# Two transformer blocks on one core: weight splits held back at the end of the convolution module, and the third tile's residual sum moved ahead in the instruction order

### Which function is being tuned?

```python
def conv_module(xn, w_in, b_in, dw_w, dw_b, ln_g, ln_b, w_out):
    h = xn @ w_in + b_in
    a, gate = jnp.split(h, 2, axis=-1)
    h = a * jax.nn.sigmoid(gate)
    h = lax.conv_general_dilated(
        h, dw_w[:, None, :], window_strides=(1,), padding=[(CONV_WIDTH - 1, 0)],
        dimension_numbers=('NWC', 'WIO', 'NWC'), feature_group_count=D_CONV) + dw_b
    h = jax.nn.silu(layernorm(h, ln_g, ln_b))
    return h @ w_out

def first_block(...):
    for l in range(DEPTH):
        h = hybrid_mixer(x, ...)
        x = layer_norm(ALPHA * x + h, ln1_g[l], ln1_b[l])
        h = memory_cross_attention(x, mem, x_wq[l], x_wkv[l], x_wo[l])
        x = layer_norm(ALPHA * x + h, ln2_g[l], ln2_b[l])
        h = conv_ffn(x, f_w_up[l], f_conv_k[l], f_conv_b[l], f_w_down[l])
        x = layer_norm(ALPHA * x + h, ln3_g[l], ln3_b[l])
    return x

def second_block(...):
    for l in range(DEPTH):
        xn = rmsnorm(h, norm_mix[l])
        # layer 0: h + mixer_ab(...); layer 1:
        h = h + conv_module(xn, ...)
        h = h + cross_attn(rmsnorm(h, norm_cross[l]), rmsnorm(mem, norm_mem[l]), ...)
        h = h + swiglu(rmsnorm(h, norm_ffn[l]), ...)
```

### What was edited?

Two things. In the convolution module a flag `hold` stops the script from adding splits from just before the mean is taken until the second channel group's SiLU, where the splits that are due are added at once; and the evacuations of the raw keys' two tiles are collected and added behind all eight channel groups instead of with the last step of their product. In the closing of a residual product, the sum of the third tile (which also frees its bank) is added right behind the first tile's transposes, while its norm stays where it was. `by_tiles`, which closes the first block's cross attention, keeps its order.

```diff
--- before.py
+++ after.py
@@ -185,6 +185,7 @@
     def __init__(self, total):
         self.total = total
         self.items, self.units, self.bank, self.prev = [], [], [], []
+        self.hold = False
         self.got = {(l, j): 0 for l in range(2) for j in range(4)}
         self.free = [(i, None) for i in range(8)]
         self.split = self.rel = 0
@@ -206,6 +207,8 @@
 
 
     def prefetch(self, i):
+        if self.hold:
+            return
         n = len(self.units) if self.total is None else self.total
         while self.split < min(i + 1 + LOOK, self.rel + NR, n):
             self.add("split", self.split)
@@ -284,6 +287,8 @@
                 kind, si, t = self.rest.pop(0)
                 if kind == "norm":
                     self.close(si, t)
+                elif kind == "ln":
+                    self.norm(si, t)
                 else:
                     self.turn_x(si, t)
 
@@ -298,9 +303,12 @@
         while any(kind == "turn" and tt <= t for kind, _, tt in self.rest):
             self.step_rest()
 
-    def close(self, si, t):
+    def leave(self, t):
         self.add("ev", self.last_res, t)
         self.give(self.last_res.grp[t])
+
+    def close(self, si, t):
+        self.leave(t)
         self.norm(si, t)
 
     def turn_x(self, si, t):
@@ -342,9 +350,10 @@
                     self.close(si, t)
                 elif t == 2:
                     self.turn_x(si, 0)
+                    self.leave(2)
                 else:
-                    late = [("norm", si, 2), ("turn", si, 2), ("norm", si, 3)] if si in (2, 5) else \
-                        [("norm", si, 2), ("norm", si, 3), ("turn", si, 2)]
+                    late = [("ln", si, 2), ("turn", si, 2), ("norm", si, 3)] if si in (2, 5) else \
+                        [("ln", si, 2), ("norm", si, 3), ("turn", si, 2)]
                     self.rest = [("turn", si, 1)] + late + [("turn", si, 3)]
             yield from self.gemm(G, None, tail=tail)
 
@@ -815,7 +824,8 @@
                 self.add("conv_mean", self.conv_g, ch, False, False)
         self.add("conv_start")
         drive((proj(), 1), (convs(), 1), (on_pe(), 1))
-        ahead = self.cross2_raw(1, 0, True)
+        later = []
+        ahead = self.cross2_raw(1, 0, True, later)
 
         def fill(n):
             for _ in range(n):
@@ -823,6 +833,7 @@
         self.add("conv_mean", self.conv_g, 7, False, False)
         fill(2)
         self.add("conv_mean", self.conv_g, 4, False, True)
+        self.hold = True
         self.add("conv_mu", self.conv_g)
         fill(2)
         self.give(self.conv_g)
@@ -845,9 +856,14 @@
                 self.add("conv_norm", m + 2)
             if m == 0:
                 fill(16)
+            if m == 1:
+                self.hold = False
+                self.prefetch(len(self.units) - 1)
+        for evac in later:
+            evac()
         self.resid2(si, "conv_w_out_2", 0, "conv", False)
 
-    def cross2_raw(self, l, j, fine=False):
+    def cross2_raw(self, l, j, fine=False, later=None):
 
         si = 6 + 3 * l + CROSS
         name, op, n, gain = (("cross_wk_2", "mem", 2, "n_mem") if j < 2 else ("cross_wq_2", "x", 4, "n_cross"))
@@ -857,7 +873,7 @@
         def evac(o):
             ev(o)
             self.got[l, j] = o + 1
-        return self.gemm(G, evac, fine=fine)
+        return self.gemm(G, evac if later is None else lambda o: later.append(lambda: evac(o)), fine=fine)
 
     def cross2(self, l):
         si = 6 + 3 * l + CROSS
```

### What does the profiler show before the change?

The page is one execution under the profiler, slowest core; times in us unless marked ns, Lnnn a source line. Parts: engine busy times, 40 slices in busy tenths (PEclk is TensorE's granted clock), DMA queues, the critical chain, the costliest instruction groups (busy, mean ns, idle before and its releaser), DMA issues. The chain is left out here.

```text
span 3484.2 us, 41689 instructions
## 1 busy us (share of the span) xinstructions
PE 3409.4 (98%) x16871; PEld 2852.1 (82%) x16871; DVE 1872.3 (54%) x3030; ACT 1402.8 (40%) x2489; POOL 252.5 (7%) x319
## 2 busy tenths in 40 slices
PE   9999999999999999999999999999999999999999
PEld 8888888888888888888887777888888877888887
DVE  5644566645565545666465694553333695544332
ACT  4543333424245433334243554544232564543231
POOL 1300210000032002000001020100000000100000
PEclk9999999999999999999999999999999999999999
DMA  4112341322231123323222222312222202313222
GB/s 159 60 50 71 105 157 67 103 97 97 92 109 55 55 84 124 126 70 101 96 97 77 75 75 93 126 58 96 97 97 97 97 28 85 109 55 103 97 97 79
DMA packets 89329, 315.13 MB, mean 90 GB/s; under 512 B 10672, under 2 KB 11440, under 8 KB 88624
## 3 DMA queue, kind: packets, MB, share of 16 engines
q1 hardware_dynamic: 89136, 312.46, 26.5%
HBM read 308.23 MB, written 4.19 MB: 90 GB/s over the span
## 5 line engine op out<-in xcount | busy, mean ns | idle before, releaser
L1158 PE MATMUL bk<-xh,wh 128*128 128x512 f32 (+1 forms) x2216 | 838.0, 378 | 4.7 <-DVE xl L1781 4.7
L1158 PE MATMUL bk<-xh,wl 128*128 128x512 f32 (+1 forms) x2216 | 830.7, 375 | 0.0
L1158 PE MATMUL bk<-xl,wh 128*128 128x512 f32 (+1 forms) x2216 | 830.1, 375 | 0.0
L1768 DVE TENSOR_TENSOR wl<-wr,wh 128x1024 fp32r<-128x1024 f32 (+1 forms) x372 | 450.0, 1217 | 671.7 <-ACT wh L1414 669.7
L1414 ACT ACTIVATE wh<-wr 128x1024 fp32r<-128x1024 f32 (+1 forms) x372 | 386.3, 1046 | 724.7 <-PE bk L1158 673.2
L1158 PEld LDWEIGHTS bk<-xh,wh 128*128 128x128 f32 x2216 | 418.7, 189 | 77.9 <-DVE wl L1774 3.8
L1158 PEld LDWEIGHTS bk<-xh,wl 128*128 128x128 f32 x2216 | 418.4, 189 | 75.5
L1158 PEld LDWEIGHTS bk<-xl,wh 128*128 128x128 f32 x2216 | 418.7, 189 | 72.1
L1158 PE MATMUL bk<-wh,ah 128*128 128x512 f32 x1184 | 467.2, 395 | 8.6 <-DVE al L2226 6.9
L1158 PE MATMUL bk<-wh,al 128*128 128x512 f32 x1184 | 462.3, 390 | 0.0
L1158 PE MATMUL bk<-wl,ah 128*128 128x512 f32 x1184 | 462.0, 390 | 0.0
(11 more groups left out here) (276 smaller groups left out, 4098.0 us busy)
## 6 DMA issues: line engine op xcount, KB each, us to landing
wr<-in_wpk SPq DMA_DIRECT2D x540, 512.0 KB, 3.3
gb<-in_ln_g SPq DMA_DIRECT2D x6, 512.0 KB, 4.0
gb<-in_ln_b SPq DMA_DIRECT2D x6, 512.0 KB, 5.5
ar<-in_xT SPq DMA_DIRECT2D x8, 256.0 KB, 6.4
wr<-in_wpk SPq DMA_DIRECT2D x8, 256.0 KB, 5.9
ar<-in_memT SPq DMA_DIRECT2D x2, 1024.0 KB, 4.7
x<-in_x SPq DMA_DIRECT2D x4, 512.0 KB, 5.2
park<-x SPq DMA_DIRECT2D x4, 512.0 KB, 6.1
```

The lines of the kernel that those rows point to most:

```text
L1158: i = pe.e.matmul(dst, lw, rw, start=g not in opened, stop=end)
L1768: dve.e.tensor_tensor(m.wl[:, s, a], m.wr[:, r, a], m.wh[:, s, a].bitcast(F32), ALU.subtract) \
```

### How long did it take before?

| | before |
|---|---|
| median of 3 runs | 3484.55 us |
| the profiled execution: its time, its span | 3486.01 us, 3484.2 us |
| TensorE matmul busy | 3409.4 us (98%) |
| TensorE weight load busy | 2852.1 us (82%) |
| VectorE busy | 1872.3 us (54%) |
| ScalarE busy | 1402.8 us (40%) |
| GpSimd busy | 252.5 us (7%) |
| mean granted TensorE clock | 0.994 |
| HBM over the span | 90 GB/s |

### Faster or slower?

Change in run time: -0.31%.

| | before | after |
|---|---|---|
| median of 6 runs | 3485.21 us (3484.4 to 3488.11) | 3474.26 us (3471.98 to 3475.63) |
| ratio | | 0.9969, 95% interval 0.9959 to 0.9978 |
| profiled execution: time, span | 3486.01, 3484.2 us | 3474.84, 3473.0 us |

The kernel is 0.31% faster, about 11 us. The forecast was 3478.8 us with a range down to 3475.5 us, and "within 0.2%" as the likeliest outcome.

A forecast was written before the change was run, and what follows sets the result against it. TensorE was taken as the bound almost everywhere, busy 98% of the span. Gains of 3.4 (module's end, net), 1.0 (clock) and 1.3 us (feed-forward ends), about 5.7 us, gave 3478.8 us, range 3475.5 to 3482.5.

The forecast's parts named there:

- The ends of the residual products: Ends of both feed-forward layers: third tile's sum no longer stands before its normalisation; 0.68 us each, 1.3 us won.
- the other ends show no such wait: Remaining ends of residual products: no TensorE wait like the 1.07 us for the third tile's normalisation, so no gain counted.
- The first channel group at the module's end: Convolution module's end: without one split and the raw keys' evacuation, the reciprocal root's copy comes 1.5 us earlier.
- at the variance: Convolution module's end: an earlier split held between mean and variance gives 0.4 us.
- The second channel group: Convolution module's end: wait of 2.79 us, mostly from the second evacuation, shrinks to some 0.7 us, 2.1 less.
- three splits released behind the second group: Convolution module's end: about 3.1 us of ScalarE delay the third and fourth channels, costing about 0.6 us.
- The clock: Convolution module's end: fall to half speed costs 3.4 us; one chance in three it disappears, 1 us on average.
- The other side: Several ends: released splits and extra VectorE step starve next products by 2 us, about 3492 us; slower given 0.06.

### Why was the prediction wrong?

The direction was right, and the two places named are places where time is won. The size was not: 5.7 us were forecast and 10.95 us measured (interval 7.7 to 14.3 us), outside the range. The main cause of the result is that TensorE idles less. At the end of the convolution module it no longer waits 4.1 and 2.8 us for the first two channel groups but 2.5 us once; with a shorter spell at the lower clock this is 6.2 to 7.0 us between the traces, and a kernel with only the convolution module's part took 3478.92 against 3484.36 us, 5.4 us less. At six ends of residual products the third tile's norm can start earlier; this is 4.8 us between the traces, and a kernel with only the sum moved took 3479.64 against 3484.36 us, 4.7 us less.

**The ends of the residual products: the step that failed most.** The prediction counted the two feed-forward ends of the first block at 0.68 us each, 1.3 us, and said that the other ends show no such wait. The size for those two was right (0.64 and 0.65 us measured), but four further ends gave 3.5 us. The statement about the others was wrong, and the rows to see it were there. The trace of the kernel before has, in the stretches 489 to 500 us and 2186 to 2196 us:

```profile
PE bk L1172 <- DVE x L1797: 1.6, 1, 1.6
...
PE bk L1381 <- DVE ar L2233: 1.8, 1, 1.8
```

The first is a mixer's end of the first block, where the transposes still wait for the layer norm after the norms of tiles 2 and 3; it and its twin of the next layer gave 0.66 and 0.74 us. The second is not even at those transposes: it is the wait of the transposes of the keys (L1381) in the second block's first cross attention, for the keys' norm. There the third tile's norm runs on ScalarE, which before the change had to wait for the sum, and the sum stood on VectorE behind the second tile's low parts and a split. Timeline of the kernel before, then of after:

```profile
2171.06 1.04 PE L1172 MATMUL bk<-cst,gb 128*128 128x128 f32 x8
...
2173.53 1.41 DVE L1774 SCALAR_TENSOR_TENSOR wl<-wr,par,wh 128x512 fp32r<-128x512 f32 x2
2174.86 0.68 DVE L1971 TENSOR_TENSOR x<-x,bk 128x512 f32<-128x512 f32 x1
2175.57 1.06 ACT L1435 ACTIVATE gb<-x 128x1024 f32<-128x1024 f32 x1 [1.57 <-DVE x L1971]
```

```profile
2168.97 1.04 PE L1188 MATMUL bk<-cst,gb 128*128 128x128 f32 x8
...
2171.81 1.05 ACT L1451 ACTIVATE gb<-x 128x1024 f32<-128x1024 f32 x1
```

From the transposes to the square it was 4.51 us and is 2.84 us, 1.67 us less. The keys' wait, some 15 us later, falls from 1.75 to 0.08 us, and with TensorE's matmuls set side by side one by one, the two traces part by the same 1.67 us there. With the sum moved early but the bank given back at its old place the same six gains appeared, so it is the order on VectorE and not the bank.

At the feed-forward end of the first block's second layer the step came out as forecast; in the kernel after, where 1.07 us had been:

```profile
1901.46 1.06 PE L1188 MATMUL bk<-cst,x 128*128 128x128 f32 x8 [0.45 <-DVE x L1813]
```

**The first channel group at the module's end: right.** Forecast were 1.5 us there and 0.4 us at the variance, for a split and one raw tile's evacuation that stood before the copy of the reciprocal root. Measured were 1.6 and 0.7 us. At the first group, holding only the splits gave 0.9 us, deferring only the evacuations 1.1 us, both 1.6 us: two queued items before one copy, and behind them a floor that TensorE's small matmul sets.

**The second channel group: right cause, wrong rest.** The forecast was 2.1 us won. The wait of 2.79 us was put down to the second evacuation; holding the splits without deferring the evacuations left 3.44 us, deferring them alone took it away (3.0 us won). But the prediction left 0.7 us of waiting, and charged 0.6 us for three splits released behind the second group. Neither appeared: the gain was 3.0 us in place of 2.1, with no charge. 0.7 us is what 1.45 us of ScalarE work leaves when the first group's three matmuls take 0.23 us each, at the full clock. They ran 0.43 us apart at the lower one and so filled the time until the second group was ready. In the kernel with only the module's part, where the clock fell later, 0.4 us of that wait did show. And the three splits (2.94 us of ScalarE in a row) end before TensorE asks for the third group, since the first two groups' 24 matmuls keep it busy until then.

**The clock: too small and of the wrong kind.** The prediction gave one chance in three that the fall to half disappears, 1.0 us on average. It did not disappear in any trace here, but it got shorter: from some fifteen matmuls at the lower level to seven, 1.7 us between the two traces. With a first wait of 4.1 us and a second of 2.8 us TensorE was idle for most of 8.5 us; with one wait of 2.5 us and steady work behind it the clock was back within 4 us. Not all of the 1.7 us need be the change's: two kernels that leave the module as it was, with only the third tile's sum moved, came out 0.9 and 0.3 us better there than the trace of before. Against them 0.8 and 1.4 us are left. The Trainium skill, "TensorE: Matmul & The Clock Gate", section "Wait — 56ns, not 53.3ns?", has matmuls of 512 columns start 426.7 ns apart at 1.2 GHz and about 216 ns apart at 2.4 GHz; the traces agree with the first (0.43 us) and show 0.227 us for the second, where every matmul has a weight load of its own.

**The other side.** That the released splits or the extra VectorE step starve the next products by 2 us at several ends, giving about 3492 us, was given a small chance. No trace shows it: the kernel with only the module's part has no stretch of 0.4 us or more on the slower side, and the two stretches on that side in the full change (1.55 us at 574 to 596 us, 0.75 us at 1055 to 1071 us) also show, at 1.2 to 1.5 and 0.5 to 0.7 us, in two kernels that change nothing before 2870 us.

Summed up, of the 5.7 us forecast against some 11: 3.5 us were missed at the ends, about 1.5 us at the second channel group, 0.7 us at the clock, and 0.4 us at the variance and the first group; by these the forecast comes to 11.8 us. From first to last matmul the two traces differ by 11.4 us: 2.3 us were lost to slow spells of the clock elsewhere, 0.5 us won at the loads and 1.3 us in the rest.

### What carries over to other kernels?

Before writing that "the other places show no such wait", list the waits of every place where the changed order occurs, and follow the chain some 15 us further: a sum that is done earlier on one engine can end a wait of another instruction on another engine. When several queued items stand before one copy, their gains are no sum: taking out either gave 0.9 or 1.1 us, both 1.6 us. Evacuations of work done ahead belong behind the chain that TensorE is waiting for, as long as their banks aren't needed; here deferring two of them alone won 5.8 us at the module's end. Holding the splits as well brought 0.4 us more in one trace and 1.2 us more in another, by where the slow spell fell; without the slow stretch it is 1.3 us. A gain of this size at a stretch where the clock changes should be looked at in several traces.

### What did the runs show of the hardware?

The spell at the lower clock is not all or nothing, and its end counts as much as its start. Behind a first wait of 2.5 us (the full change, and the kernel with only the module's part) one stretch of 4 us shows the low clock, at a mean of 0.57 and 0.60, and the next is at 1.00 and 0.98. With waits of 3.16 and 3.44 us, in the kernel that only held the splits, two in a row show it, as they do with 4.09 and 3.47 us in the kernel that only moved the sum (0.58 and 0.57); with 4.09 and 2.79 us, in the kernel before, three do (0.54, 0.50, 0.68). The kernel that only held the splits:

```profile
2898.00:2902.00 4.00, 0.56 (x3) 0.13 (x1) 1.46 (x3) 3.33 (x8) 0.89 (x2) 0.53 0.02 4
2902.00:2906.00 4.00, 4.00 (x12) 3.15 (x13) 4.00 (x5) 4.00 (x7) 0.00 (x0) 0.62 0.35 104
```

Where the spell falls, and how long it is, also shifts from trace to trace with the same code at the module's end: the full change had it on the first group's matmuls (0.43 us apart), the module's part alone behind them (0.31 us and less), and the module's end gained 7.0 us in the one and 6.2 us in the other.
